# Second layer's output product of a two-layer decoder trunk, computed by halves of its inputs

## The chip, the cores and the metric

The kernel runs on one core of a Trainium2 chip. The metric is the device time in microseconds (us) of one execution. A core has five engines that run their own instruction streams and meet at semaphores: TensorE (PE; its weight loads are listed as PEld), VectorE (DVE), ScalarE (ACT), GpSimd (POOL) and SyncE (SP), which here only issues transfers.

## The reference, cut to what matters

One inference step of a two-layer trunk runs over 512 prompt tokens and 8 sample tokens together (520 columns), with a model width of 1024. The second layer mixes forgetting attention (8 heads, 512 channels) and a Conformer convolution module (512 channels); their outputs are joined and go through one output projection:

```python
u = a * jax.nn.sigmoid(gate)
y_d, conv_state = _causal_dwconv(u, conv_prev, conv_w)
y_d = jax.nn.silu(_layernorm(y_d + conv_b, ln_g, ln_b))
out = jnp.concatenate([o_c.reshape(b_, l_, -1), y_d], axis=-1) @ w_out
...
x = _layernorm(DN_ALPHA * x + m, ln_g[layer, 0], ln_b[layer, 0])
x = _layernorm(DN_ALPHA * x + _ffn(x, ffn_w_in[layer], ffn_w_out[layer]), ln_g[layer, 1], ln_b[layer, 1])
```

`o_c` is the attention's output, `y_d` the convolution's. Everything is f32.

## The kernel before, in words

**Layout.** All activations lie transposed: 128 channels on the partitions, the 520 tokens along a row. A matrix of 1024 channels is eight chunks of 128. PSUM, where TensorE writes, has eight banks; two accumulators of two banks each (banks 0 and 1, and 2 and 3) take the output tiles of a product in turn, a tile being 128 output channels by 520 tokens.

**Products in three parts.** f32 accuracy comes from splitting both operands into a rounded part and the rest: weights `wh` and `wl`, activations for instance `conv_hi` and `conv_lo`. `three` (L950 to L959) issues six matmuls for each chunk: `wh` by hi, `wh` by lo and `wl` by hi, each for two halves of 260 tokens.

**Weights.** They come in slots of 128 by 1024: four raw buffers that SP fills, two rounded pairs `wh`, `wl`. For each slot ScalarE rounds (`rounded`, L418) and GpSimd subtracts (`rest`, L816, semaphore `w_rest`). `next_rounded` looks two slots ahead, and its ScalarE instruction waits until TensorE has used up the slot that lay in the same buffer (`slot_used`). Products follow one another without a break: the last two calls of one product round the first two slots of the next.

**The product in question**, `cd_out` (L1443), has eight slots, one for each output tile. TensorE runs, tile by tile, the four convolution chunks and then the four attention chunks (`order=(4, 5, 6, 7, 0, 1, 2, 3)`). On the first tile it waits for each chunk's split (`x_split`); `acc_free` tells it that VectorE has emptied the accumulator.

**What comes in.** In the 16 steps of the attention (`for n in range(STEPS)`), VectorE also works through the convolution's taps, and through its mean and variance after step 11. Behind the last step come, on VectorE and in this order: `mask_values(7)` (L2082), the reciprocal of the deviation (L2154), the scaling of the four convolution rows (L2156), `keep_past` and `evacuate(3)` (L2089, L2075), the cached part of the attention (L2169 to L2171, semaphore `y_cd`), the four `conv_lo` (L2175) and the four `fox_lo` (L2178). ScalarE runs `conv_out` (SiLU, L777, and rounding to `conv_hi`, L465), then, behind `y_cd`, rounds to `fox_hi`. TensorE's last work of the attention is `value_sums(7)` (L1389).

**What goes out.** For each tile, VectorE's `residual` (L1519 to L1538) adds the accumulator to `ALPHA` times x (L1525), adds the row to a running sum for the mean (L1529), and computes `xl` (L1537), the rest of the scaled row. In between, ScalarE's `scaled_and_rounded` rounds the scaled row to `xh` (L477). `product_before_ln` calls it after `next_rounded` of the same slot, but ahead of it in the last slot. The next product, `f1_in`, reads `xh` and `xl` chunk by chunk and takes the mean and deviation into account afterwards. Its first tile needs all eight. Behind `f1_in` (44 slots) comes `f1_out` (16 slots), and the last layer norm.

## Time and profile before

| | |
|---|---|
| median of 3 runs | 1463.98 us (1459.19 to 1464.34) |
| the profiled execution, its time | 1462.34 us |
| its span on the core | 1460.5 us |
| TensorE busy | 1375.7 us, 94% of the span |
| VectorE, ScalarE, GpSimd busy | 816.5, 451.1 and 581.3 us |
| mean granted TensorE clock | 0.966 |
| eight tiles of `cd_out` | from 998.8 to 1046.1 us |

All points in time are us from the start of the span. "Busy" counts an engine as busy also while an instruction waits inside it for a port. Matmuls overlap a little in these records, so that the pitch from start to start tells what one costs. A line of the timeline gives the start, the duration, the engine, the line, and in brackets the idle time before it and what ended that. A granted clock of 1.00 is TensorE's full speed.

### The profile page before, as it was taken

What the parts mean: (1) busy time and instruction counts of PE and PEld (TensorE: products, weight loads), DVE (VectorE), ACT (ScalarE), POOL (GpSimd) and SP (SyncE); (2) the same over time, 40 slices, a digit from 0 to 9 for tenths busy, and PEclk for the clock granted to TensorE, in tenths of its full rate; (3) what the DMA queues carried; (4) which work ended last, traced back from release to release, by engine and by line L of the source; (5) the groups of instructions that cost most, each with busy time, mean ns of one, the idle gap of its engine ahead of it and who ended that gap; (6) DMA issues with size and microseconds to landing.
All of it is one profiled execution on the core that took longest, in us unless ns stands there. A gap on an engine that the chain in (4) does not pass through costs nothing.

```text
span 1460.5 us, 29458 instructions
## 1 busy us (share of the span) xinstructions
PE 1375.7 (94%) x11678; PEld 1280.4 (88%) x11678; DVE 816.5 (56%) x994; ACT 451.1 (31%) x595; POOL 581.3 (40%) x253
## 2 busy tenths in 40 slices
PE   7999978999999999999899987897989999999994
PEld 5999947999999999999889963357989999999994
DVE  2263664677754454232866997936587745550045
ACT  2332213243332232121433242354343323231122
POOL 2333401435556555443232222002445655664451
PEclk9999968999999999999999996999999999999997
DMA  5222201222232333222677999881322233233211
GB/s 220 83 78 73 88 15 34 88 76 89 76 117 65 112 107 108 82 90 72 210 269 262 325 318 252 286 279 68 101 74 86 86 88 97 88 114 99 79 40 58
DMA packets 88174, 180.80 MB, mean 124 GB/s; under 512 B 30042, under 2 KB 30059, under 8 KB 87587
## 3 DMA queue, kind: packets, MB, share of 16 engines
q1 hardware_dynamic: 87346, 175.82, 37.6%
q0 software_dynamic: 752, 3.92, 1.2%
q8 instruction: 54, 0.88, 0.2%
q14 instruction: 22, 0.17, 0.0%
HBM read 173.66 MB, written 6.05 MB: 123 GB/s over the span
## 4 chain that ended last, share of the span: by engine, by line
PE 82%; DVE 8%; ACT 2%; SPq 2%; issue 2%; DMA 1%; POOL 1%; ACTq 0%; DVEq 0%; POOLq 0%
PE ps L958 71%; PE ps L1264 2%; SPq L366 2%; DVE pj L1991 2%; PE ps L1147 1%; PE ps L1381 1%; DMA pages<-in_cache_v 1%; PE ps L1079 1%; SPq L359 1%; PE ps L1138 1%; DVE sq L1556 1%; POOL wl L816 1%; DVE sq L1554 1%; PE ps L1235 1%; PE ps L1217 0%
## 5 line engine op out<-in xcount | busy, mean ns | idle before, releaser
L816 POOL TENSOR_TENSOR wl<-raw,wh 128x1024 fp32r<-128x1024 f32 (+1 forms) x180 | 496.1, 2757 | 719.5 <-ACT wh L418 719.5
L958 PE MATMUL ps<-xh,wh 128*128 128x260 f32 x2112 | 434.9, 287 | 17.9 <-DVE xl L1605 9.9
L958 PE MATMUL ps<-xl,wh 128*128 128x260 f32 x2112 | 429.0, 284 | 0.0
L958 PE MATMUL ps<-xh,wl 128*128 128x260 f32 x2112 | 428.9, 284 | 0.0
L418 ACT ACTIVATE wh<-raw 128x1024 fp32r<-128x1024 f32 (+1 forms) x180 | 201.2, 1118 | 599.1 <-PE ps L958 594.0
L958 PEld LDWEIGHTS ps<-xh,wh 128*128 128x128 f32 x2112 | 330.4, 190 | 26.4 <-issue 15.3
L958 PEld LDWEIGHTS ps<-xl,wh 128*128 128x128 f32 x2112 | 329.7, 190 | 0.0
L958 PEld LDWEIGHTS ps<-xh,wl 128*128 128x128 f32 x2112 | 329.1, 190 | 0.0
L958 PE MATMUL ps<-hh,wh 128*128 128x260 f32 x704 | 142.1, 283 | 0.0
L958 PE MATMUL ps<-hh,wl 128*128 128x260 f32 x704 | 141.5, 282 | 0.0
L958 PE MATMUL ps<-hl,wh 128*128 128x260 f32 x704 | 141.3, 282 | 0.0
L1569 DVE COPY wgb<-ps 128x2 f32<-128x2 f32 x88 | 13.9, 158 | 177.9 <-PE ps L958 177.8
L1633 DVE SCALAR_TENSOR_TENSOR hid_t<-hid_t,wgb,gate_t 128x520 f32<-128x520 f32 x42 | 111.6, 2658 | 2.0 <-ACT gate_t L544 0.5
L958 PEld LDWEIGHTS ps<-hl,wh 128*128 128x128 f32 x704 | 108.7, 188 | 0.0
L958 PEld LDWEIGHTS ps<-hh,wh 128*128 128x128 f32 x704 | 108.4, 188 | 0.1
L958 PEld LDWEIGHTS ps<-hh,wl 128*128 128x128 f32 x704 | 108.3, 188 | 0.0
L1991 DVE SCALAR_TENSOR_TENSOR pj<-upad_flat,par,pj 128x512 f32<-128x512 f32 x120 | 86.0, 775 | 0.0
L863 POOL TENSOR_TENSOR hl<-hid_t,hh 128x520 f32 (+1 forms) x42 | 55.6, 1323 | 62.7 <-ACT hh L548 62.7
L1525 DVE SCALAR_TENSOR_TENSOR x<-x,ps 128x520 f32<-128x520 f32 x24 | 16.7, 696 | 109.9 <-PE ps L958 109.9
L548 ACT ACTIVATE hh<-hid_t 128x520 fp32r<-128x520 f32 (+1 forms) x42 | 26.9, 639 | 145.6 <-DVE hid_t L1633 145.6
L1487 DVE SCALAR_TENSOR_TENSOR x<-x,ps 128x520 f32<-128x520 f32 x8 | 5.6, 696 | 97.1 <-PE ps L958 97.1
L1537 DVE SCALAR_TENSOR_TENSOR xl<-x,par,xh 128x520 fp32r<-128x520 f32 x24 | 52.3, 2181 | 11.6 <-ACT xh L477 11.6
(331 smaller groups left out, 1521.1 us busy)
## 6 DMA issues: line engine op xcount, KB each, us to landing
raw<-in_w_f_in SPq DMA_DIRECT2D x88, 512.0 KB, 3.5
pages<-in_cache_kt SPq DMA_DIRECT2D x128, 256.0 KB, 4.2
pages<-in_cache_v SPq DMA_DIRECT2D x128, 256.0 KB, 4.4
raw<-in_w_f_out SPq DMA_DIRECT2D x32, 704.0 KB, 4.0
raw<-in_w_ab_in SPq DMA_DIRECT2D x24, 512.0 KB, 3.6
raw<-in_w_cd_in SPq DMA_DIRECT2D x20, 512.0 KB, 3.6
raw<-in_w_ab_out SPq DMA_DIRECT2D x8, 512.0 KB, 3.6
raw<-in_w_cd_out SPq DMA_DIRECT2D x8, 512.0 KB, 5.4
```

Of the source, the lines that this page charges most:

```text
L359: ids = nc.values_load_multi_w_load_instructions(table[0:1, bass.ds(n, 8)], engines=(mybir.EngineType.SP,), min_val=0, max_val=PHYS - 1)[1]
L366: sp.dma_start(pages[:, s, g, :], cache[bass.ds(ids[4 * h + g], 1)].rearrange("o p n -> p (o n)"))\
L418: nc.scalar.activation(wh[:, j % SPLIT, 0:b * P], raw[:, j, 0:b * P], ACT.Copy).then_inc(w_rounded, 1)
L548: nc.scalar.activation(hh[:, bass.ds(m, 1), :].rearrange("p o n -> p (o n)"), (up_0 if first else hid_t)[:], ACT.Copy)\
L816: nc.gpsimd.tensor_tensor(wl[:, j % SPLIT, 0:b * P], raw[:, j, 0:b * P], wh[:, j % SPLIT, 0:b * P].bitcast(F32), ALU.subtract).then_inc(w_ ...
L863: nc.gpsimd.tensor_tensor(hl[:, bass.ds(m, 1), :].rearrange("p o n -> p (o n)"), src[:], hh[:, bass.ds(m, 1), :].rearrange("p o n -> p (o ...
L958: mm = nc.tensor.matmul(out[h], w[:, slot, block_at * P:block_at * P + P], rows[k][:, HT * h:end if h else HT], start=start and a, stop=st ...
L1264: mm = nc.tensor.matmul(ps[32 * g:32 * g + 32, 5 + 2 * two, P * s:P * s + P], q_wide[:, two, 32 * pair:32 * pair + 32], pages[:, s, g, P * ...
L1525: V.scalar_tensor_tensor(out=halves(x[:, m, :]), in0=halves(x[:, m, :]), scalar=ALPHA, in1=acc(m), op0=ALU.mult, op1=ALU.add).then_inc(acc ...
L1537: V.scalar_tensor_tensor(out=xl[:, m, 0:T], in0=x[:, m, :], scalar=par[:, at + 2 * m:at + 2 * m + 1], in1=xh[:, m, 0:T].bitcast(F32), op0= ...
L1633: V.scalar_tensor_tensor(out=up[:], in0=up[:], scalar=wgb[:, at, 1:2], in1=gate[:], op0=ALU.add, op1=ALU.mult)\
L1991: ins = V.scalar_tensor_tensor(out=out, in0=upad[:, t, j:j + TP], scalar=wd[:, t, j:j + 1], in1=out, op0=ALU.mult, op1=ALU.add)
```

## The change

The product `cd_out` is computed in two passes over all eight tiles: the first pass multiplies only the four convolution chunks and adds `ALPHA` times x, the second only the attention chunks, and adds to x. There are 16 accumulations of four chunks where there were eight of eight; a slot of weights now holds four chunks of two tiles, in an order that the host prepares. On TensorE the pass for `cd_out` is written out in full, without a loop. On VectorE, the reciprocal and scaling of the convolution rows (`conv_scaled`) move to the end of step 15, ahead of `mask_values(7)`; the four `conv_lo` move ahead of `keep_past`, `evacuate(3)` and the cached part; the four `fox_lo` come behind the first four emptied tiles of the first pass. On ScalarE, the rounding to `fox_hi` comes behind the rounding of the product's third slot. In the second pass `halves_before_ln` rounds the rows of a slot's two tiles behind `next_rounded` of that slot, in the last slot ahead of it.

```diff
--- before.py
+++ after.py
@@ -251,6 +251,7 @@
         gate_scaled, up_scaled, wgb_ready = sem("gate_scaled"), sem("up_scaled"), sem("wgb_ready")
         cd_scaled, cd_done = sem("cd_scaled"), sem("cd_done")
         gate_ready = sem("gate_ready")
+        half_done = sem("half_done")
         hid_ready = sem("hid_ready")
         hid_hi = sem("hid_hi")
         hid_split = sem("hid_split")
@@ -283,10 +284,10 @@
         s_ready_all, m_diag, m_cast, s_shifted, p_all, l_part, l_sum, pv_all = (
             sem(n) for n in ("s_ready_all", "m_diag", "m_cast", "s_shifted", "p_all", "l_part", "l_sum", "pv_all"))
         u_ready, d_tap, d_sampled, y_cd = (sem(n) for n in ("u_ready", "d_tap", "d_sampled", "y_cd"))
...
@@ -294,7 +295,7 @@
         PH = {}
         s0 = t0 = 0
         for name, slots, tiles in (("ab_in", 24, 24), ("ab_out", 8, 8), ("f0_in", 44, 44), ("f0_out", 16, 8),
-                                   ("cd_in", 20, 20), ("cd_out", 8, 8), ("f1_in", 44, 44), ("f1_out", 16, 8)):
+                                   ("cd_in", 20, 20), ("cd_out", 8, 16), ("f1_in", 44, 44), ("f1_out", 16, 8)):
             PH[name] = (s0, slots, t0, tiles)
             s0, t0 = s0 + slots, t0 + tiles
         SLOTS = s0
@@ -488,6 +489,32 @@
                         next_rounded(name, i, j, i == n - 1)
                         if not last:
                             scaled_and_rounded(name, idx, i, j)
+
+            def halves_before_ln(name, idx, inside=None):
+
+                s, _, t, _ = PH[name]
+                at = PARAM_AT["ln_gb"] + 16 * LN_OF[idx]
+
+                def of_tile(m):
+                    act.wait_ge(acc_free[m % 2], (t + KD + m) // 2 + 2)
+                    if m == 0:
+                        nc.scalar.activation(xh[:, :, T:TX], par[:, at:at + 16].rearrange("p (k c) -> p k c", c=2), ACT.Copy)\
+                            .then_inc(gb_hi, 1)
+                    nc.scalar.activation(xh[:, m, 0:T], x[:, m, :], ACT.Copy, scale=par[:, at + 2 * m:at + 2 * m + 1])\
+                        .then_inc(x_hi, 1)
+
+                for i in range(2):
+                    for j in range(4):
+                        last = i == 1 and j == 3
+                        if last:
+                            of_tile(6)
+                            of_tile(7)
+                        next_rounded(name, i, j, i == 1)
+                        if i == 0 and inside:
+                            inside(j)
+                        if i == 1 and not last:
+                            of_tile(2 * j)
+                            of_tile(2 * j + 1)
 
             def squares(idx, part):
 
@@ -799,11 +826,14 @@
                     conv_deviation()
             turned_copy(STEPS - 1)
             conv_out()
-            act.wait_ge(y_cd, 1)
-            for k in range(4):
-                split_rows(fox_hi, pj2[:, k, :], k)
-
-            product_before_ln("cd_out", 3)
+            def heads_split(j):
+
+                if j == 0:
+                    act.wait_ge(y_cd, 1)
+                    for k in range(4):
+                        split_rows(fox_hi, pj2[:, k, :], k)
+
+            halves_before_ln("cd_out", 3, heads_split)
             gated("f1_in", 3)
             product_and_squares("f1_out", 4)
             normalise_last(4)
@@ -1029,6 +1059,24 @@
                 with pe.Fori(start, slots // 4) as i:
                     body(i)
 
+            def product_halves(name, split, rows, first):
+
+
+                s, _, t, _ = PH[name]
+                hi, lo = rows
+                for half in range(2):
+                    for j in range(4):
+                        pe.wait_ge(w_rest, s + 4 * half + j + 1)
+                        for t2 in range(2):
+                            m = KD * half + 2 * j + t2
+                            pe.wait_ge(acc_free[t2], (t + m) // 2 + 1)
+                            out = [ps[:, 2 * t2 + h, 0:HT] for h in range(2)]
+                            for k in range(4):
+                                if j == 0 and t2 == 0:
+                                    pe.wait_ge(x_split, split + 4 * half + k + 1)
+                                mm = three(out, j % 2, 4 * (first ^ half) + k, 4 * t2 + k, hi, lo, k == 0, k == 3)
+                            mm.then_inc(slot_used if t2 else half_done, 1)
+
             def mean_sums(idx):
 
                 j = LN_OF[idx]
@@ -1440,7 +1488,7 @@
             outputs(STEPS - 1)
             value_sums(NB - 1)
 
-            product("cd_out", split=4 * KD, rows=cd_rows, order=(4, 5, 6, 7, 0, 1, 2, 3))
+            product_halves("cd_out", 4 * KD, cd_rows, 1)
             product("f1_in", split=5 * KD, ln=3)
             product("f1_out", idx=4)
             sums(4)
@@ -1526,6 +1574,43 @@
                                            op0=ALU.mult, op1=ALU.add).then_inc(acc_free[m % 2], 1)
                     if 0 < m < KD - 1:
                         dve.wait_ge(acc_free[m % 2], (t + m) // 2 + 2)
+                        link(V.tensor_tensor(rstd[:], x[:, 0, :] if m == 1 else rstd[:], x[:, m, :], ALU.add))
+                        if m == KD - 2:
+                            dve.sem_inc(ln_part, 1)
+                    if m == 0:
+                        dve.wait_ge(gb_hi, LN_OF[idx] + 1)
+                        V.tensor_tensor(xl[:, :, T:TX], par[:, at:at + 16].rearrange("p (k c) -> p k c", c=2),
+                                        xh[:, :, T:TX].bitcast(F32), ALU.subtract).then_inc(gb_split, 1)
+                    dve.wait_ge(x_hi, hi + m + 1)
+                    V.scalar_tensor_tensor(out=xl[:, m, 0:T], in0=x[:, m, :], scalar=par[:, at + 2 * m:at + 2 * m + 1],
+                                           in1=xh[:, m, 0:T].bitcast(F32), op0=ALU.mult, op1=ALU.subtract).then_inc(x_split, 1)
+
+            def of_half(name, half, m):
+
+                s, _, t, _ = PH[name]
+                n = KD * half + m
+                if m % 2:
+                    dve.wait_ge(slot_used, SPLIT + s + n // 2 + 1)
+                else:
+                    dve.wait_ge(half_done, HALF_BASE[name] + n // 2 + 1)
+
+            def first_half(name, m):
+
+                of_half(name, 0, m)
+                V.scalar_tensor_tensor(out=halves(x[:, m, :]), in0=halves(x[:, m, :]), scalar=ALPHA, in1=acc(m),
+                                       op0=ALU.mult, op1=ALU.add).then_inc(acc_free[m % 2], 1)
+
+            def second_halves(name, idx):
+
+                s, _, t, _ = PH[name]
+                at = PARAM_AT["ln_gb"] + 16 * LN_OF[idx]
+                hi = {0: 2, 1: 3, 3: 5}[idx] * KD
+                for m in range(KD):
+                    of_half(name, 1, m)
+                    dve.wait_ge(acc_free[m % 2], (t + KD + m) // 2 + 1)
+                    V.tensor_tensor(halves(x[:, m, :]), halves(x[:, m, :]), acc(m), ALU.add).then_inc(acc_free[m % 2], 1)
+                    if 0 < m < KD - 1:
+                        dve.wait_ge(acc_free[m % 2], (t + KD + m) // 2 + 2)
                         link(V.tensor_tensor(rstd[:], x[:, 0, :] if m == 1 else rstd[:], x[:, m, :], ALU.add))
                         if m == KD - 2:
                             dve.sem_inc(ln_part, 1)
@@ -2115,6 +2200,13 @@
                 dve.wait_ge(cv_var, h + 1)
                 V.tensor_scalar(rstd[:, cols(h)], ps[:, 6, 0:HT], 1.0 / 512, None, ALU.mult).then_inc(cv_taken, 1)
 
+            def conv_scaled():
+
+                dve.wait_ge(cv_std, 1)
+                link(V.reciprocal(rstd[:], rstd[:]))
+                for k in range(4):
+                    V.tensor_tensor(pj2[:, CD_GATE + k, :], pj2[:, CD_GATE + k, :], rstd[:], ALU.mult).then_inc(cv_scaled, 1)
+
             unit_max(0)
             dve.wait_ge(p_all, 1)
             for b in range(2):
@@ -2148,12 +2240,13 @@
                     conv_center(n - CONV_AT - 1)
                 elif n in (CONV_AT + 3, CONV_AT + 4):
                     conv_variance(n - CONV_AT - 3)
+                elif n == CONV_AT + 5:
+                    conv_scaled()
             assert tapped == [CF_TAPS] * 4
             mask_values(NB - 1)
-            dve.wait_ge(cv_std, 1)
-            link(V.reciprocal(rstd[:], rstd[:]))
             for k in range(4):
-                V.tensor_tensor(pj2[:, CD_GATE + k, :], pj2[:, CD_GATE + k, :], rstd[:], ALU.mult).then_inc(cv_scaled, 1)
+                dve.wait_ge(x_hi, 4 * KD + 1 + k)
+                V.tensor_tensor(conv_lo[:, k, :], pj2[:, CD_GATE + k, :], conv_hi[:, k, :].bitcast(F32), ALU.subtract).then_inc(x_split, 1)
             keep_past(NB - 1)
             evacuate(3)
             dve.wait_ge(past_copied, NB)
@@ -2170,13 +2263,14 @@
                 link(V.tensor_tensor(acc_o, acc_o, cached, ALU.add))
                 last = V.tensor_tensor(pj2[r, CD_Q:CD_Q + 4, TP:T], acc_o, of(small_d[r, :]), ALU.mult)
             last.then_inc(y_cd, 1)
-            for k in range(4):
-                dve.wait_ge(x_hi, 4 * KD + 1 + k)
-                V.tensor_tensor(conv_lo[:, k, :], pj2[:, CD_GATE + k, :], conv_hi[:, k, :].bitcast(F32), ALU.subtract).then_inc(x_split, 1)
+            for m in range(4):
+                first_half("cd_out", m)
             for k in range(4):
                 dve.wait_ge(x_hi, 4 * KD + 5 + k)
                 V.tensor_tensor(fox_lo[:, k, :], pj2[:, CD_Q + k, :], fox_hi[:, k, :].bitcast(F32), ALU.subtract).then_inc(x_split, 1)
-            residual("cd_out", 3)
+            for m in range(4, KD):
+                first_half("cd_out", m)
+            second_halves("cd_out", 3)
             hidden("f1_in", 3)
             residual_and_center("f1_out", 4)
             normalise_last(4)
@@ -2187,6 +2281,7 @@
 LN_OF = [0, 1, None, 2, 3]
 NEXT = {"ab_in": "ab_out", "ab_out": "f0_in", "f0_in": "f0_out", "f0_out": "cd_in", "cd_in": "cd_out",
         "cd_out": "f1_in", "f1_in": "f1_out", "f1_out": None}
+HALF_BASE = {"cd_out": 0}
 OUT_AB = 4
 OUT_CD = 8
 
@@ -2206,6 +2301,12 @@
     parts = w.shape[0] // (P * blocks)
     w = w.reshape(parts, blocks, P, w.shape[1] // P, P)
     return np.ascontiguousarray(w.transpose(3, 0, 2, 1, 4)).reshape(-1, P, blocks * P)
+
+
+def _half_slots(w, first):
+
+    w = w.reshape(2, 4, P, 4, 2, P)[[first, 1 - first]]
+    return np.ascontiguousarray(w.transpose(0, 3, 2, 4, 1, 5)).reshape(8, P, KD * P)
 
 
 def _constants():
@@ -2258,7 +2359,7 @@
     arrays["w_ab_out"] = _slots(arr(ab_w_out), KD)
     cq, ck, cv, cf, ca, cgate = np.split(arr(cd_w_in), np.cumsum([512, 512, 512, 8, 512]), axis=1)
     arrays["w_cd_in"] = _slots(np.concatenate([cq, cgate, ca, ck, cv], 1), KD)
-    arrays["w_cd_out"] = _slots(arr(cd_w_out), KD)
+    arrays["w_cd_out"] = _half_slots(arr(cd_w_out), 1)
     for l in range(2):
         wi = arr(ffn_w_in)[l].reshape(D, 2, KF, P).transpose(0, 2, 1, 3).reshape(D, 2 * DFF)
         arrays[f"w_f{l}_in"] = _slots(wi, KD)
```

## Rows read from the trace of the kernel before

**Rows 1.** Chain of waits in order of time, 989 to 1053 us: start, duration, work.
```profile
989.36 0.69 DVE v_rows L2082
990.05 3.32 DVE rstd L2154
994.01 1.91 DVE pj L2156 x3
995.99 0.60 DVE pj L2075
997.93 0.71 DVE conv_lo L2175
998.77 53.41 PE ps L958 x432
```

**Rows 2.** Timeline of TensorE, 990 to 1004 us.
```profile
990.90 1.05 PE L1389 MATMUL ps<-con,v_rows 128*128 128x1 f32 x8
998.77 0.77 PE L958 MATMUL ps<-conv_hi,wh 128*128 128x260 f32 x2 [6.82 <-DVE conv_lo L2175]
...
1001.51 0.49 PE L958 MATMUL ps<-conv_hi,wh 128*128 128x260 f32 x2
1001.84 0.40 PE L958 MATMUL ps<-conv_lo,wh 128*128 128x260 f32 x2
...
1003.05 0.40 PE L958 MATMUL ps<-fox_hi,wh 128*128 128x260 f32 x2
```

**Rows 3.** Timeline of ScalarE, 984 to 999 us.
```profile
984.44 0.73 ACT L771 ACTIVATE rstd<-rstd,eps_c 128x520 f32<-128x520 f32 x1
...
989.37 1.28 ACT L777 ACT_TABLE_LOAD   x1
994.12 2.96 ACT L777 ACTIVATE pj<-pj,par 128x520 f32<-128x520 f32 x4 [3.47 <-DVE pj L2156]
996.99 2.20 ACT L465 ACTIVATE conv_hi<-pj 128x520 fp32r<-128x520 f32 x4
```

**Rows 4.** Windows: length; PE, PEld, DVE, ACT, POOL busy; granted clock; DMA share; GB/s.
```profile
994.00:994.90 0.90, 0.00 (x0) 0.00 (x0) 0.90 (x3) 0.78 (x2) 0.00 (x0) 0.98 0.00 0
995.00:998.70 3.70, 0.00 (x0) 0.00 (x0) 3.52 (x12) 3.70 (x7) 0.00 (x0) 0.50 0.00 0
1085.90:1088.40 2.50, 0.01 (x1) 0.00 (x0) 2.50 (x2) 1.68 (x2) 2.50 (x2) 1.00 0.00 0
1088.40:1091.00 2.60, 2.58 (x21) 2.58 (x22) 2.53 (x4) 0.00 (x0) 2.60 (x1) 1.00 0.49 158
```

**Rows 5.** Timeline of VectorE, one tile of the product.
```profile
1017.63 0.70 DVE L1525 SCALAR_TENSOR_TENSOR x<-x,ps 128x520 f32<-128x520 f32 x1 [1.51 <-PE ps L958]
1018.36 0.70 DVE L1529 TENSOR_TENSOR rstd<-rstd,x 128x520 f32<-128x520 f32 x1
1019.48 2.40 DVE L1537 SCALAR_TENSOR_TENSOR xl<-x,par,xh 128x520 fp32r<-128x520 f32 x1 [0.42 <-ACT xh L477]
1023.38 0.70 DVE L1525 SCALAR_TENSOR_TENSOR x<-x,ps 128x520 f32<-128x520 f32 x1 [1.51 <-PE ps L958]
```

**Rows 6.** Timelines of ScalarE and of GpSimd, the same tile.
```profile
1017.69 1.06 ACT L418 ACTIVATE wh<-raw 128x1024 fp32r<-128x1024 f32 x1 [4.07 <-PE ps L958]
1018.65 0.71 ACT L477 ACTIVATE xh<-x,par 128x520 fp32r<-128x520 f32 x1
1018.83 2.49 POOL L816 TENSOR_TENSOR wl<-raw,wh 128x1024 fp32r<-128x1024 f32 x1 [3.26 <-ACT wh L418]
```

**Rows 7.** Line L1537 over the whole span: min/median/max ns.
```profile
L1537 DVE SCALAR_TENSOR_TENSOR xl<-x,par,xh x24: 747/2398/3202, 256.1 to 1047.9; 128x520 fp32r<-128x520 f32 x24
```

**Rows 8.** Timelines of GpSimd and VectorE, another two encounters.
```profile
1053.41 2.40 POOL L816 TENSOR_TENSOR wl<-raw,wh 128x1024 fp32r<-128x1024 f32 x1 [2.14 <-ACT wh L418]
1054.71 2.52 DVE L1548 SCALAR_TENSOR_TENSOR x<-ps,x 128x520 f32<-128x520 f32 x4
...
840.90 0.70 DVE L1880 SCALAR_TENSOR_TENSOR pj<-pj,rstd 128x520 f32<-128x520 f32 x1
841.11 2.75 POOL L816 TENSOR_TENSOR wl<-raw,wh 128x1024 fp32r<-128x1024 f32 x1 [5.85 <-ACT wh L418]
841.52 2.37 DVE L1917 COPY q_wide<-qblk 128x8 f32<-128x8 f32 x1
```

**Rows 9.** Waits of TensorE from 1120 us to the end.
```profile
PE ps L1057 <- DVE x L1503: 0.6, 1, 0.6
```

**Rows 10.** Timeline of TensorE, restart after an idle stretch in the next product.
```profile
1088.42 0.51 PE L958 MATMUL ps<-xh,wh 128*128 128x260 f32 x2 [2.52 <-POOL wl L816]
1088.77 0.41 PE L958 MATMUL ps<-xl,wh 128*128 128x260 f32 x2
```

More of the change, by code:

```diff
@@ L285, in bass_hybrid_step @@
         u_ready, d_tap, d_sampled, y_cd = (sem(n) for n in ("u_ready", "d_tap", "d_sampled", "y_cd"))
-        self_staged, m_part, m_rows, r_ready, past_copied, l_copied, blocks_clear = (
-            sem(n) for n in ("self_staged", "m_part", "m_rows", "r_ready", "past_copied", "l_copied", "blocks_clear"))
-        cv_mean, cv_centered, cv_sq, cv_var, cv_taken, cv_std, cv_scaled, cv_out, cv_hi = (
-            sem(n) for n in ("cv_mean", "cv_centered", "cv_sq", "cv_var", "cv_taken", "cv_std", "cv_scaled", "cv_out", "cv_hi"))
+        m_part, m_rows, r_ready, past_copied, l_copied = (
+            sem(n) for n in ("m_part", "m_rows", "r_ready", "past_copied", "l_copied"))
+        cv_mean, cv_centered, cv_sq, cv_var, cv_taken, cv_std, cv_scaled, cv_out = (
+            sem(n) for n in ("cv_mean", "cv_centered", "cv_sq", "cv_var", "cv_taken", "cv_std", "cv_scaled", "cv_out"))
         block = ctx.enter_context(nc.Block())
```

## The prediction

> **What bounds the kernel now.** The page comes first: TensorE is busy for 94% of the span, so a change helps where it takes idle time or slow clock from TensorE, and hurts where it adds them. Next I read the chain of waits around the changed product. It leaves TensorE at the end of the attention and runs through VectorE: masking, a reciprocal of 3.3 us, the scaling of the convolution rows, the last attention copies, the first `conv_lo`, and then 53 us of matmuls without a break [rows 1]. TensorE's timeline shows the same from the other side: its last attention matmuls end at 992.0, it idles 6.82 us, released by `conv_lo`, and from 998.77 it runs [rows 2]. Two things are to be seen in it. First, the attention chunks are not waited for: `fox_hi` follows the four convolution chunks at 1003.05 on the usual pitch. Moving them further back hides nothing that is not already hidden. What can be won is the start of the product, by the moved VectorE work. Second, the restart is slow: up to 1001.51 a pair of matmuls takes about 0.43 us against 0.24 later, and the granted clock is 0.50 (1.2 GHz) until then [rows 2, 4].
>
> Third, I read the rhythm of one tile on VectorE, ScalarE and GpSimd. A tile takes 5.75 us (1017.63 to 1023.38). VectorE empties the accumulator (0.70), adds to the mean (0.70), waits 0.42 for `xh`, and needs 2.40 for `xl`; then it idles 1.51 [rows 5]. The 2.40 is no work. The same instruction takes 0.75 us where GpSimd is idle [rows 7]; here it was issued at 1019.48 while GpSimd's subtraction ran from 1018.83 to 1021.32, and it ended 0.56 behind that [rows 5, 6]. An instruction of VectorE with two inputs in SBUF stands still while GpSimd subtracts. One that takes an operand from PSUM does not: four centerings took 2.52 in the midst of such a subtraction [rows 8]. And if VectorE is first, GpSimd gets in behind the running instruction, ahead of the next: the subtraction at 841.11 was stretched to 2.75, and the copy behind it on VectorE took 2.37 [rows 8].
>
> The Trainium skill has this as a rule (SBUF — State Buffer, section SBUF: two separate sides): the pair of ports that VectorE and GpSimd share is an exclusive lock held for a whole instruction, also against VectorE instructions with two SBUF inputs. The trace agrees: 2.40 against 0.75 us. By a rule of shared bandwidth `xl` would be ready about 0.7 us earlier, and each stall below 0.7 us shorter; I go by the rows.
>
> **The change, part by part.**
>
> *The earlier start.* `conv_scaled` now follows `keep_past(6)` in step 15 and waits only for the deviation, ready at 985.2 [rows 3]. The reciprocal (3.4) ends at 988.6, the first scaled row is there at 989.3, 4.7 us earlier. What is late next is ScalarE: behind its last attention copy it loads the SiLU table from 989.37 for 1.28, so SiLU starts at 990.65 where it was 994.12, 3.47 earlier, and `conv_hi` at 993.5 instead of 996.99 [rows 3]. Its first row is there at 994.15, `conv_lo` is no longer queued behind the copies and the cached part (995.9 to 997.9), takes 0.71 and TensorE starts 0.14 later, as before [rows 1, 2]: 995.1 against 998.77, a gain of **3.7 us**. The masking moves from 989.4 to 991.2; only `value_sums(7)` waits for it, and ends at about 993.1. Reciprocal and scaling otherwise pass nobody: VectorE has nothing else there. The chain for `y_cd` ends at 999.0 rather than 997.9 and is covered by the whole first pass.
>
> *The clock.* In the trace the clock was still 1.00 or 0.98 up to 994.9, 2.9 us after the last matmul, and then 0.50 [rows 4]. With idle time from 993.1 to 995.1 only, I expect it to stay. A wait of 2.52 us elsewhere left it at 1.00 [rows 4, 10]. The six pairs until 1001.51 took 2.74 us where 1.45 would do [rows 2]: a gain of **1.3 us**, 0 at the other end.
>
> *First pass.* The same 48 matmuls in a slot, so 2.88 us for each half tile and 5.75 for a slot; rounding (1.06) and subtraction (2.49) of a slot still have the whole pitch. VectorE's emptying takes 0.70 from PSUM, unhindered. ScalarE does `fox_hi` behind the rounding of slot 2 (from about 1001), done by 1004. One place is tight: `fox_lo` starts at 1007.6, and GpSimd is released for slot 3 at 1008.0. By the encounter of rows 8 it gets in behind the first `fox_lo` (1008.2 to 1010.6), the other three end at 1012.4, the fifth tile is emptied by 1013.1, and TensorE, which wanted that accumulator at 1012.4, loses **0.9 us** (0 if VectorE keeps its turn, 1.5 if it is blocked at once). The eight more emptyings (8 × 0.70) and the 192 matmuls that were in a loop and are now written out I cost at nothing: VectorE idles in that stretch, and TensorE's other unrolled stretches run on pitch. [...]
>
> *Second pass.* Here a new wait arises. ScalarE's queue holds, for a slot, first the rounding of a weight slot, which waits until TensorE has finished **both** tiles of the slot, and only then the two `xh`. VectorE's queue holds, for each tile, emptying, mean, `xl`. So `xl` of the even tile cannot start until both tiles are done, and the emptying of the odd tile is queued behind that `xl`. TensorE goes on with one half tile in the other accumulator and then needs the odd tile's. Counted from the moment when the odd tile is done, as the trace counts from 1017.63: rounding to 1.1, GpSimd from 1.2 to 3.7, `xh` at 1.7, `xl` issued at 1.85, held until GpSimd is done and finished at 4.25 (1021.88) [rows 5, 6]. Then 0.70 of emptying to 4.95, and 0.14 to TensorE: 5.1. TensorE would have started that half tile at 2.88 less the 0.2 by which a tile's first matmul precedes the end of the last: 2.7. Stall 2.4, and 0.1 for the restart (a first pair of 0.35 us instead of 0.24 [rows 10]). It occurs at tiles 3, 5 and 7 (the first time in the guise of the small `xl` instruction that goes ahead, which is held just the same): 3 × 2.5 = **7.6 us** with rounding. If the hold were not there, `xl` would end at 2.6 and the stall be 0.8: 2.4 in all is the low end. Behind tile 7 the last slot has its `xh` ahead of the rounding, and `xl` of tile 7 is ready about 3.1 us after TensorE's end; `f1_in` needs the eighth chunk 5 us after its start. So nothing is passed on but the delay, and that in full: TensorE waits 0.6 us in all from 1120 us to the end [rows 9].
>
> *Transfers.* SP issues the same 16 slots in the same order, and their data lie there long before; nothing.
>
> *Sum.* −3.7 −1.3 +0.9 +7.6 = +3.5 us, on the profiled execution's 1462.34 (span 1460.5 and 1.8 around it): 1465.8. The median of the runs before is 1.6 us higher, within their own spread of 5; I say **1466**.
>
> **Rivals.**
>
> *The early start wins.* The stalls of the second pass are small because VectorE or GpSimd interleave otherwise than I read. For it: the 0.75 us form exists. Against it: the same `xl` took about 2.4 in most of its 24 cases [rows 7]. Time: 1462.3 −5.0 +2.4 = 1459.7; without any stall 1457.3.
>
> *The clock falls in the stalls.* This is the case on the slower side. In each of the three waits of 2.4 us the granted clock drops to 0.50, and TensorE pays 1.3 us at each restart as at 998.77, and pays at the start of the product as well. Price 4 × 1.3 more than in my sum: 1471.0. It decides from the point at which a wait of about 2.4 us, recurring every 8 us, lowers the clock. Against it: after 2.52 us the clock was still 1.00 [rows 4], though that was a single wait. The Trainium skill speaks for it (TensorE: Matmul & The Clock Gate, section A second HAM failure mode: psum-queue depth-cycling): a TensorE that idles briefly and often while it cycles through accumulators can swing between both clocks. No row here shows such a series.
>
> *No early start.* The reordering does what it says, but something other than VectorE holds the start (`fox_hi` chunks were never waited for, so the two passes themselves bring nothing), and only the new stalls remain: 1462.3 +8.5 = 1470.8. For it: ScalarE's chain is only 3.5 us ahead. Against it: each of its links is a row.
>
> **How the numbers follow.** My case 0.68 (its own range 1463 to 1468.5: clock 0 or −1.3, `fox_lo` 0 to 1.5, noise of a run), the early start wins 0.14, the clock falls 0.10, no early start 0.08. The range reaches from 1459.5 to 1471. Half a per cent, about what a measurement of this kernel can tell from no change, is 7.3 us: faster means under 1456.7, slower over 1471.3. Faster takes a part of the first rival (0.05), slower about half of the clock's case and a little of the last (0.09); the same 0.86.
>
> **What would show it.** Right: the product's first matmul near 995 with a clock of 1.00; three idle stretches of TensorE of about 2.4 us, 8 us apart, released by the emptying in `second_halves`; first passes without any but one short wait; the second pass 30 us long against 23 for the first; and nothing changed in the rhythm of `f1_in`. Wrong: `xl` of even tiles at 0.75 us, waits at half clock, or a start after 997.

## The result, and the profile after

The changed kernel ran in 1471.32 us (median of 5 runs, 1467.72 to 1471.78) against 1460.7 for the kernel before (5 runs); the ratio is 1.0059, with a 95% interval of 1.0040 to 1.0078. Timed again on another occasion beside three other kernels it took 1468.02 us (12 runs, 1465.61 to 1473.29) against 1464.24, a ratio of 1.0034 (1.0020 to 1.0048). So it is slower, by 5 to 9 us. The forecast was 1466, +3.5 us, in a range from 1459.5 to 1471: the first median lies 0.3 above the range, the second inside. "Within 0.5%" had been given 0.86; the first series lies just outside of it, the second inside.

The profiled execution took 1467.72 us with a span of 1465.8. First, TensorE around the start of the product and in its two passes (start, duration, and the idle time before with its releaser):

```profile
989.32 1.05 PE L1437 MATMUL ps<-con,v_rows 128*128 128x1 f32 x8 [0.85 <-DVE v_rows L2167]
992.52 0.77 PE L988 MATMUL ps<-conv_hi,wh 128*128 128x260 f32 x2 [2.15 <-DVE conv_lo L2249]
1012.69 0.48 PE L988 MATMUL ps<-conv_hi,wh 128*128 128x260 f32 x2 [0.42 <-DVE x L1600]
1029.40 0.51 PE L988 MATMUL ps<-fox_hi,wh 128*128 128x260 f32 x2 [2.09 <-DVE x L1611]
1037.37 0.50 PE L988 MATMUL ps<-fox_hi,wh 128*128 128x260 f32 x2 [1.95 <-DVE x L1611]
1041.76 0.51 PE L988 MATMUL ps<-fox_hi,wh 128*128 128x260 f32 x2
1047.07 0.51 PE L988 MATMUL ps<-fox_hi,wh 128*128 128x260 f32 x2 [2.15 <-DVE x L1611]
```

Against [rows 2] the idle time ahead of the product fell from 6.82 to 2.15 us. In its place stand three waits for the emptying in the second pass (L1611), at tiles 3, 5 and 7 (counted from 0), and a short one in the first pass. The line at 1041.76, without a wait, is the start of tile 6: tile 5, which began at 1037.37, took 4.39 us where a half tile at full clock takes 2.88. What makes the three waits is on VectorE, ScalarE and GpSimd, here behind tiles 2 and 3:

```profile
1032.64 1.06 ACT L419 ACTIVATE wh<-raw 128x1024 fp32r<-128x1024 f32 x1 [2.52 <-PE ps L988]
1033.60 0.71 ACT L503 ACTIVATE xh<-x,par 128x520 fp32r<-128x520 f32 x1
```
```profile
1033.78 2.38 POOL L846 TENSOR_TENSOR wl<-raw,wh 128x1024 fp32r<-128x1024 f32 x1 [5.73 <-ACT wh L419]
```
```profile
1031.63 0.70 DVE L1614 TENSOR_TENSOR rstd<-rstd,x 128x520 f32<-128x520 f32 x1
1034.42 2.29 DVE L1622 SCALAR_TENSOR_TENSOR xl<-x,par,xh 128x520 fp32r<-128x520 f32 x1 [2.09 <-ACT xh L503]
1036.63 0.68 DVE L1611 TENSOR_TENSOR x<-x,ps 128x520 f32<-128x520 f32 x1
```

One chain is to be seen: TensorE ends the slot at 1032.6, ScalarE rounds the next weights and then `xh`; VectorE, idle for 2.09 us, gets `xh`, is held by GpSimd's subtraction until 1036.2, and only then empties the odd tile (1036.63), for which TensorE, now at tile 5, has waited since 1035.4. This is the rhythm of [rows 5, 6] with an accumulator waiting behind it.

The second thing is the clock. Windows of this execution (length; busy PE, PEld, DVE, ACT, POOL; granted clock; DMA share; GB/s): the start of the product, between the first two waits, behind the second wait, and behind the wait for GpSimd in the next product.

```profile
992.50:998.00 5.50, 5.48 (x27) 5.50 (x27) 3.58 (x12) 0.73 (x2) 0.00 (x0) 0.53 0.00 0
1029.40:1037.30 7.90, 6.02 (x48) 5.81 (x48) 5.63 (x6) 2.40 (x3) 2.38 (x1) 1.00 0.20 66
1037.37:1042.30 4.93, 4.93 (x28) 4.93 (x29) 2.75 (x4) 0.71 (x1) 0.00 (x0) 0.65 0.34 103
1092.30:1098.00 5.70, 5.70 (x34) 5.70 (x35) 3.92 (x5) 1.36 (x2) 3.48 (x2) 0.70 0.62 182
```

The end of the stage is the mean that VectorE takes in `f1_in`: 1053.98 before, 1057.84 here.

```profile
1057.84 0.70 DVE L1628 TENSOR_SCALAR mean<-ps 128x520 f32<-128x520 f32 x1 [4.78 <-PE ps L1087]
```

**A measure for the stage.** Single executions of one kernel differ by several us, much of it in the attention ahead of the product. So each trace is read from three points: the start of the attention's last outputs (`outputs(15)`, 28 matmuls), the product's first matmul, and that mean. In the kernel before they are at 989.22, 998.77 and 1053.98 (9.55 and 55.21 us apart), in the changed one at 986.71, 992.52 and 1057.84 (5.81 and 65.32). In three of the traces (moves only, both emptied first, waits filled again) the eight attention matmuls just ahead of the outputs ran at half clock, 1.83 to 1.89 us instead of 1.06, and the outputs began later for it. Their 5 us in the first column, against 5.8, are that draw and no gain of the order.

| kernel | outputs to product | product to mean | idle times in the product | ratio to before (95%) |
|---|---|---|---|---|
| before | 9.55 | 55.21 | none | 1 |
| changed | 5.81 | 65.32 | 0.42; 2.09, 1.95, 2.15 | 1.0059 (1.0040 to 1.0078) |
| changed, again | 5.81 | 65.91 | 0.42; 2.09, 1.85, 2.22 | 1.0034 (1.0020 to 1.0048) |
| two passes only | 9.56 | 66.56 | 0.42; 2.09, 1.95, 2.22 | 1.0075 (1.0058 to 1.0092) |
| moves only | 5.01 | 57.67 | 2.01 for `fox_lo` | 0.9975 (0.9965 to 0.9985) |
| `xh` ahead | 5.81 | 57.40 | 0.42 | 0.9979 (0.9963 to 0.9994) |
| both emptied first | 4.95 | 56.00 | 0.42; 0.31 | 0.9987 (0.9974 to 1.0000) |
| GpSimd behind `xl` | 5.81 | 59.54 | 0.42; 0.46, 0.77, 0.45 | 0.9997 (0.9986 to 1.0008) |
| waits filled | 5.81 | 63.90 | as changed, filled | 1.0010 (0.9998 to 1.0021) |
| waits filled, again | 4.99 | 61.64 | as changed, filled | 1.0026 (1.0011 to 1.0041) |

### The profile page after: what moved, and what is told of

It is laid out like the page before. It is cut to its first block, busy times and chain, and to the rows that moved or that the text cites. A ratio compares the mean times of both kernels' runs of the same rounds, so it can differ in the third digit from the quotient of the medians.

```text
span 1465.8 us, 29471 instructions
## 1 busy us (share of the span) xinstructions
PE 1380.3 (94%) x11678; PEld 1284.3 (88%) x11678; DVE 815.0 (56%) x1002; ACT 451.5 (31%) x595; POOL 581.1 (40%) x253
## 4 chain that ended last, share of the span: by engine, by line
PE 81%; DVE 8%; ACT 3%; issue 3%; SPq 2%; DMA 1%; POOL 1%; ACTq 0%; DVEq 0%; POOLq 0%
PE ps L988 70%; PE ps L1312 2%; SPq L367 2%; DVE pj L2076 2%; PE ps L1195 1%; PE ps L1127 1%; DMA pages<-in_cache_v 1%; PE ps L1429 1%; SPq L360 1%; PE ps L1186 1%; DVE sq L1641 1%; POOL wl L846 1%; DVE sq L1639 1%; ACT wh L419 1%; PE ps L1403 1%
## 5 line engine op out<-in xcount | busy, mean ns | idle before, releaser
L1573 DVE SCALAR_TENSOR_TENSOR x<-x,ps 128x520 f32<-128x520 f32 x16 | 11.1, 696 | 96.2 <-PE ps L988 96.2
L1535 DVE SCALAR_TENSOR_TENSOR x<-x,ps 128x520 f32<-128x520 f32 x8 | 5.6, 697 | 97.1 <-PE ps L988 97.1
L1517 DVE COPY pj<-ps 128x520 f32<-128x520 f32 (+1 forms) x24 | 16.6, 697 | 73.2 <-PE ps L988 72.9
```

The source lines that it names most:

```text
L1517: V.tensor_copy(dst[:, bass.ds(m, 1), :].rearrange("p o (h n) -> p (o h) n", h=2), acc(j))\
```

## The experiments

### The two halves of the change

*Two passes only.* VectorE's moves are undone in the changed kernel:

```diff
-                elif n == CONV_AT + 5:
-                    conv_scaled()
             assert tapped == [CF_TAPS] * 4
             mask_values(NB - 1)
-            for k in range(4):
-                dve.wait_ge(x_hi, 4 * KD + 1 + k)
-                V.tensor_tensor(conv_lo[:, k, :], pj2[:, CD_GATE + k, :], conv_hi[:, k, :].bitcast(F32), ALU.subtract).then_inc(x_split, 1)
+            conv_scaled()
...
             last.then_inc(y_cd, 1)
+            for k in range(4):
+                dve.wait_ge(x_hi, 4 * KD + 1 + k)
+                V.tensor_tensor(conv_lo[:, k, :], pj2[:, CD_GATE + k, :], conv_hi[:, k, :].bitcast(F32), ALU.subtract).then_inc(x_split, 1)
```

> The changed kernel with VectorE's two moves undone: two passes alone. Queue theory: no early start (7.8 us from the last attention output to the product), the three waits of 2.1 us stay, with what they do to the clock: 8 to 13 us slower than before (ratio 1.006 to 1.009), and 3 to 4 us slower than the changed kernel. Rival, the early start costs the clock what it gains: the same time as the changed kernel within 1 us.

Measured 1.0075: within the theory's span, and in the stage 9.56 + 66.56 us, 11.4 more than before. That it is 3 to 4 us slower than the changed kernel is not shown by the times, which were taken in different series: its interval overlaps that of the changed kernel's 1.0059 and lies above that of its 1.0034. The start is where it was, the three waits are there, and two of them are followed by a slow clock: the window from 1045 to 1050 us, behind the second, was granted 0.66 (see the fence), the one from 1054.7 to 1060, behind the third, 0.68.

```profile
1045.00:1050.00 5.00, 5.00 (x29) 5.00 (x30) 2.70 (x4) 0.67 (x2) 0.00 (x0) 0.66 0.31 102
```

*Moves only.* The kernel before, with `conv_scaled` at the end of step 15 and the four `conv_lo` ahead of `keep_past`, and nothing else.

> The kernel before, with the single-pass product, and of the change only VectorE's two moves: reciprocal and scaling at the end of step 15, conv_lo ahead of the last attention copies. Queue theory: the two passes bring nothing, so this has the whole gain: TensorE starts the product 7.8 - 3.75 = 4.0 us after the last attention output instead of 7.8; a longer slow-clock stretch at the start may take back 1 us: 2.5 to 4 us faster than before (ratio 0.997 to 0.998), and not slower than the kernel with xh ahead. Rival, the passes hide something: this one waits for fox_hi or fox_lo in the first tile for over 1 us, and the kernel with xh ahead is faster by that.

Measured 0.9975, 3.6 us faster. But the rival's mark is there too:

```profile
994.11 0.48 PE L958 MATMUL ps<-conv_hi,wh 128*128 128x260 f32 x2 [2.27 <-DVE conv_lo L2164]
999.23 0.80 PE L958 MATMUL ps<-fox_hi,wh 128*128 128x260 f32 x2 [2.01 <-DVE fox_lo L2183]
```

With the early start, the attention chunks are 2.01 us late in the first tile, and TensorE resumes at half clock (0.80 us for a pair). The two passes do hide something, though only once the start is early; in the times it does not show, as the next kernel, which hides it, measured 0.9979 against 0.9975.

### Where the second pass loses

*`xh` ahead.* One move on ScalarE in the changed kernel:

```diff
+                        if i == 1 and not last:
+                            of_tile(2 * j)
                         next_rounded(name, i, j, i == 1)
...
                         if i == 1 and not last:
-                            of_tile(2 * j)
                             of_tile(2 * j + 1)
```

> The changed kernel, but in the second pass ScalarE rounds the row of a slot's even tile (xh) ahead of the weight slot's rounding instead of behind it. Queue theory (the loss is VectorE's queue: the odd tile's emptying stands behind an xl that waits for xh, behind a rounding that waits for both tiles, and then for GpSimd): the three waits of TensorE of about 2.1 us in the second pass are gone, the second pass takes 23 us, and with the early start of 3.7 us the kernel is 1 to 3 us faster than the one before (ratio 0.998 to 0.999). Rival, accumulators: sixteen emptyings of half tiles from two accumulators are too tight by themselves: waits of over 1 us for the emptying remain at three or more tiles, and the ratio stays at 1.003 or more.

Measured 0.9979, just below the 0.998 to 0.999 expected. No wait is left in the second pass, and from product to mean it takes 57.40 us instead of 65.32. `xl` is still held by GpSimd at times (2.39 us at 1024.21), but no emptying that TensorE needs is queued behind it for long enough. The rival of the accumulators falls: sixteen emptyings from two accumulators fit.

*Both emptied first.* VectorE's order in the second pass instead of ScalarE's; `emptied` is the emptying with the mean, `split` is `xl`:

```diff
-                for m in range(KD):
...
+                for j in range(4):
+                    emptied(2 * j)
+                    emptied(2 * j + 1)
+                    split(2 * j)
+                    split(2 * j + 1)
```

> The changed kernel, but in the second pass VectorE empties both tiles of a slot (and adds them to the mean) before it writes either xl; ScalarE's and GpSimd's order are as in the changed kernel, so xl of the even tile is as late as there (about 4.2 us after the odd tile's end) and still held by GpSimd. Queue theory: only what is queued behind xl matters, so the three waits of about 2.1 us go, down to 0.4 us or less at tiles whose emptying still meets an xl; ratio to the kernel before 0.998 to 1.000, as with xh ahead. If the late xl itself is what costs (the next product starting late), the ratio stays above 1.003.

Measured 0.9987. One wait of 0.31 us is left, and one of 0.34 ahead of the next product, which starts when tile 6 is emptied. `xh` and `xl` are here at least as late as in the changed kernel; only the emptying no longer stands behind them. So the late `xl` costs nothing that shows: the loss is what is queued behind it.

*GpSimd behind `xl`.* The queue stays as it is, and the hold is taken out:

```diff
-            product("cd_out")
+            for i in range(2):
+                for j in range(4):
+                    if i == 1 and j < 3:
+                        pool.wait_ge(x_split, 5 * KD + 2 * j + 1)
+                    next_rest("cd_out", i, j, i == 1)
```

> The changed kernel, but in the second pass GpSimd's subtraction of a weight slot waits until VectorE has written xl of that slot's even tile. ScalarE's order is as in the changed kernel. Queue theory with the hold by GpSimd: xl takes 0.75 us instead of 2.3, the three waits of TensorE shrink from 2.1 to about 0.6 us, and the kernel is 4 to 7 us faster than the changed one (ratio to the kernel before 0.999 to 1.003). If the hold is no part of it and xl is simply long there: xl stays at 2.3 us and the waits at 2.1.

Measured 0.9997. The `xl` of the even tile takes 0.76 us, and 1.7 us of idle time are left of 6.2. But they are not the same three waits made shorter: they stand at tiles 3, 4 and 6.

```profile
1029.19 0.51 PE L992 MATMUL ps<-fox_hi,wh 128*128 128x260 f32 x2 [0.46 <-DVE x L1615]
1033.10 0.48 PE L992 MATMUL ps<-fox_hi,wh 128*128 128x260 f32 x2 [0.77 <-DVE x L1615]
1039.55 0.48 PE L992 MATMUL ps<-fox_hi,wh 128*128 128x260 f32 x2 [0.45 <-DVE x L1615]
```
```profile
1027.77 0.76 DVE L1626 SCALAR_TENSOR_TENSOR xl<-x,par,xh 128x520 fp32r<-128x520 f32 x1 [0.44 <-ACT xh L503]
1028.45 0.69 DVE L1615 TENSOR_TENSOR x<-x,ps 128x520 f32<-128x520 f32 x1
1029.17 2.38 DVE L1618 TENSOR_TENSOR rstd<-x 128x520 f32<-128x520 f32 x1
1031.58 0.76 DVE L1626 SCALAR_TENSOR_TENSOR xl<-x,par,xh 128x520 fp32r<-128x520 f32 x1
1032.26 0.69 DVE L1615 TENSOR_TENSOR x<-x,ps 128x520 f32<-128x520 f32 x1
```

At tile 3 no instruction of VectorE ahead of the emptying is held any more, and 0.46 us of 2.09 remain: that part is ScalarE's queue, and 1.6 us were GpSimd's hold. The hold has moved behind the emptying: now the addition to the mean (two inputs in SBUF, at 1029.17) takes 2.38 us, and the emptying of the next even tile (1032.26) is queued behind it. So tiles 4 and 6 wait (0.77 and 0.45), the next product waits 0.73 us for the emptying of tile 6 in the same way, and tiles 5 and 7, which then come later, do not wait. The emptying itself, with an operand in PSUM, has its 0.69.

### What part the clock has

*Waits filled.* Extra matmuls run where TensorE would wait, into banks that nobody reads:

```diff
                             m = KD * half + 2 * j + t2
+                            if half and j and t2:
+                                for n in range(14):
+                                    nc.tensor.matmul(ps[:, 6 + n % 2, 0:HT], wh[:, j % 2, 0:P], hi[0][:, 0:HT], start=True, stop=True)
                             pe.wait_ge(acc_free[t2], (t + m) // 2 + 1)
```

> The changed kernel with 14 extra matmuls (about 1.7 us) on TensorE ahead of each of the three waits of the second pass, into PSUM banks that nobody reads then: the emptying comes no earlier, TensorE only looks busy while it waits. Clock theory (of the changed kernel's loss of 8.6 us about 6.5 are the waits, and some 2 us more are half clock behind them): waits shrink to 0.3 to 0.5 us on the record, the granted clock is 1.00 in the whole second pass, and the kernel is 1 to 4 us faster than the changed one: ratio to the kernel before 1.003 to 1.005. If the clock is no part of the loss: ratio 1.006 as the changed kernel, or more.

> The kernel with filled waits, beside the changed one. Waits alone (small clock part): 2 us faster than the changed kernel. Clock (each of the three waits, and what comes behind them, can bring a stretch at half clock): 4 to 7 us faster, ratio to the kernel before 1.000 to 1.003, since the first time the ratios were 1.001 and 1.0059.

> The changed kernel itself, timed beside the other three, so that the clock's part is read on one chip. Ratio to the kernel before 1.004 to 1.008, as measured first. If the clock falls behind the waits in some executions and not in others, its times spread over 4 us or more.

The changed kernel was timed again beside the filled one. The clock was 1.00 in the second pass of both filled traces:

```profile
1029.20:1052.00 22.80, 21.96 (x178) 21.53 (x179) 16.22 (x19) 7.93 (x10) 5.14 (x3) 1.00 0.21 68
```

The restarts there, in the first filled trace, at tiles 5 and 7:

```profile
1037.16 0.51 PE L988 MATMUL ps<-fox_hi,wh 128*128 128x260 f32 x2 [0.28 <-DVE x L1614]
1045.43 0.51 PE L988 MATMUL ps<-fox_hi,wh 128*128 128x260 f32 x2 [0.56 <-DVE x L1614]
```

They are 8.27 us apart, against 9.70 in the changed kernel (1037.37 to 1047.07), where the clock fell between them: one fall costs 1.4 us. In the changed kernel's second trace two of the three waits were followed by a fall (0.77 and 0.64 behind the first and the third). From product to mean the filled kernel took 63.90 with a slow start; the changed one, with as slow a start and one fall, 65.32.

In time the first series gave 1.0010, better than the 1.003 to 1.005 expected, which seemed to put most of the loss on the clock. Side by side with the changed kernel it is 1.0026 against 1.0034, a difference of 0.0008 with intervals of ±0.0015 on each. That is about 1 us where 4 to 7 were expected. So the traces show a part of about 1.4 us for each fall; the times do not establish one, and bound the whole at about 4 us. The large part that the first comparison suggested was scatter between series.

*Start filled.* Three extra matmuls of 260 columns behind the last outputs and eight behind `value_sums(7)`, in four kernels (`filler(n)` issues n of them):

```diff
             outputs(STEPS - 1)
+            filler(3)
             value_sums(NB - 1)
+            filler(8)
```

> The kernel with xh ahead, with 3 extra matmuls behind the last attention output and 8 behind value_sums(7), in the idle time before the product. Clock theory: in the changed kernel and in the one with xh ahead the clock was 0.50 for the first 4 to 5 us of the product, which costs 2.4 us; with the idle time filled it is 1.00, or shorter at 0.50, and the ratio falls from 0.998 to 0.9965. Rival: the clock had fallen for what TensorE did in the last attention steps, before the idle time; then the filling changes nothing (0.998), or delays the product if it is too long.

> The kernel with VectorE's two moves alone and the single-pass product, with the same 11 extra matmuls ahead of the product. It was at clock 1.00 at the start in its trace, and at 0.50 behind a wait of 2.0 us for fox_lo in the first tile, which the two passes do not have. If the passes are worth that wait, this is 1 to 2 us slower than the kernel with xh ahead and the same filling (ratio 0.9975 against 0.9965); if both come out alike, the passes bring nothing that can be measured.

> The changed kernel with the three waits filled and also the 11 extra matmuls ahead of the product: what is left is order alone. By the queues: -3.7 (start), +0.5 (fox_lo), +6.5 (three waits), no part of the clock but that of the first start, which the kernel before has and this has not (-1.3): +2 us, ratio 1.000 to 1.0025, and 1 to 2 us under the kernel with filled waits alone.

> The changed kernel with VectorE emptying both tiles of a slot first, and the start filled. Candidate that keeps the two passes. No waits over 0.4 us in the product and a clock of 1.00: 3.7 + 1.3 - 0.8 = 4.2 us faster than the kernel before, ratio 0.9965 to 0.9975; not different from the kernel with xh ahead and the start filled (0.9969).

The ratios are 0.9969 (0.9958 to 0.9980) with `xh` ahead, 0.9980 (0.9967 to 0.9993) with the moves only, 1.0030 (1.0017 to 1.0044) with the waits filled as well, and 0.9991 (0.9979 to 1.0004) with both tiles emptied first. None differs from its own kernel without the filling by more than the intervals. Two expectations were missed clearly: waits and start filled was to be at most 1.0025 and below the kernel with filled waits alone (1.0026); both emptied first was to be at most 0.9975. The trace of the first kernel says why the filling brings so little (the line at 990.12 holds the eight extra matmuls behind `value_sums(7)`):

```profile
990.12 3.75 PE L1492 MATMUL ps<-con 128*128 128x260 f32 x16
993.52 0.59 PE L989 MATMUL ps<-conv_hi,wh 128*128 128x260 f32 x2
```

The clock is 1.00, and the product up to the mean takes 55.20 us against 57.40. But the filling was too long: the product starts 7.31 us after the outputs instead of 5.81. Of 2.2 us won 1.5 are given back. Between `xh` ahead and moves only nothing can be told: with the start filled 0.9969 against 0.9980, without it 0.9979 against 0.9975.

Both `xh` ahead and moves only beat the kernel before and the changed one. The first keeps the two passes and differs from the changed kernel by one moved call.

## Why the prediction was right or wrong

**The early start: right.** 3.7 us forecast, 3.74 measured (9.55 to 5.81 us from the outputs to the product). ScalarE's table load, not VectorE, set it, as worked out: SiLU followed the load without a gap.

**The clock at the start: wrong in this trace.** The step was "I expect it to stay", worth −1.3 us. It was read from the kernel before, where the clock fell 2.9 us behind the last attention matmul (near 994.9). In the changed kernel it fell near 990.8, 0.4 us behind the last one, and stayed at half for the first half tile: that took 5.24 us from start to start (992.52 to 997.76) where 2.88 were due, 2.4 us lost against 1.4 before (998.77 to 1003.05, [rows 2]). In other executions with the same idle time (both emptied first, the second of waits filled) it was 1.00 throughout. It is not a fixed term, but one between −1.4 and +1.0 us that an execution draws.

**The first pass: right in mechanism, smaller in size.** GpSimd did get in behind the first `fox_lo` (the four took 4.75 us where four free ones take 2.5); the wait was 0.42 us, 0.6 with its restart, against 0.9, because that subtraction took 2.39 instead of 2.49 and all of it came a little earlier relative to the product.

**"The passes hide nothing": wrong.** I read from the kernel before that TensorE does not wait for `fox_hi`, and concluded that later chunks bring nothing. That holds only for the start at 998.77. With the start moved forward, the attention chunks become what is late next, by 2.01 us. I had drawn that conclusion for ScalarE's table load but not for this chain. It did not hurt the sum, since the first pass covers it, but the rival without early start was argued from it.

**The three waits: right in place, cause and number.** Forecast 2.4 us and 0.1 for the restart at tiles 3, 5 and 7. The profile shows idle times of 2.09, 1.95 and 2.15; from start to start, which is what they cost, the three tiles come 2.25, 2.11 and 2.31 us late, and each restart costs 0.1: 7.0 us against 7.6. GpSimd's 2.38 instead of 2.49 and a quicker hand-over make the difference (from the slot's end to the restart 4.87 and 4.73 where 5.1 was worked out). That the order of the queues is the cause is shown: a change of ScalarE's order alone, or of VectorE's alone, removes the waits, and the removal of the hold leaves 1.7 us of 6.2 in the product and adds 0.7 behind it.

**The clock behind the waits: the rival was partly right.** I gave it 0.10, on the ground of a single wait of 2.52 us that left the clock at 1.00. In three traces with the three waits, one, two and two of them were followed by half clock. Its price of 1.3 us each was about right: in the profiled execution the one fall cost 1.5 us (tile 5 took 4.39 us, and the first pair of tile 6 was slow too); against the filled kernel it was 1.4. In the next product a wait of 2.5 us that both kernels have cost 1.5 us more than in [rows 4, 10], by the draw.

**The sum, again.** −3.7 (start) +1.0 (start clock) +0.6 (first pass) +7.0 (waits) +1.5 (clock behind one) = +6.4; the stage took 6.4 us more (71.13 against 64.76). With 1.5 us from the draw in the next product, and 2.5 us that the attention ended earlier in this execution, the span grew by 5.3. The mechanical terms alone give +3.9 where the prediction had −3.7 +0.9 +7.6 = +4.8. Its total of +3.5 is near the +3.9 by luck: it took off 1.3 for a clock that did not come, and had 0.9 too much for the waits. The timed series say +5.0 and +8.6. The mis-sized term is the clock: forecast −1.3, in this trace +2.5 (1.0 and 1.5). What in the first series goes beyond that, the runs do not settle.

## What to carry to other kernels

When a product is cut into shorter tiles, follow every queue with the new pitch: an instruction that waits for two tiles, placed ahead of work for the first of them, turns two accumulators into one. Empty accumulators ahead of everything that can wait, and check which instructions two engines can hold from each other. After moving a start forward, walk the whole list of what it used to cover, and not only the first item.

## What the runs showed of the hardware

Idle times of TensorE of about 2 us did not have a fixed price. In traces of nearly the same order, the product behind an idle time of 2.15 to 2.27 us began at a granted clock of 0.50 in five (changed twice, `xh` ahead, GpSimd behind `xl`, waits filled) and of 1.00 in three (moves only, both emptied first, waits filled again). What separates them is the clock a few us earlier. In the three it had been at half during the attention matmuls from 8 to 5 us ahead of the product (0.51 to 0.52 over these 3 us) and had risen again before the wait; in all five of the others it had been 1.00 there. The waits filled, with both draws (the same two stretches, from 8 to 5 us ahead and the last 3):

```profile
984.30:987.30 3.00, 2.81 (x31) 1.83 (x32) 2.96 (x4) 1.74 (x3) 0.00 (x0) 1.00 0.89 361
989.30:992.30 3.00, 0.85 (x9) 0.79 (x8) 0.85 (x2) 3.00 (x6) 0.00 (x0) 0.70 0.00 0
```
```profile
985.10:988.10 3.00, 3.00 (x14) 1.07 (x13) 2.97 (x5) 1.67 (x2) 0.00 (x0) 0.52 0.37 149
990.10:993.10 3.00, 0.74 (x7) 0.68 (x7) 0.84 (x2) 3.00 (x6) 0.00 (x0) 1.00 0.00 0
```

Eight traces out of eight go together in this way; no run was made to test it. The two levels are 1.2 and 2.4 GHz. Why an execution has the one or the other during the attention, and what decides behind the waits of the second pass, is left open.

In the Trainium skill (SBUF — State Buffer, section SBUF: two separate sides) whichever engine starts first holds the shared ports for its whole instruction. The traces agree, and add an order: where VectorE had four such instructions queued back to back, GpSimd came in behind the first (4.75 us for the four `fox_lo` in the changed kernel and in two passes only; 2.53 in moves only, where GpSimd was idle).
